# A hybrid decoder step on eight cores: contractions with 16 or 2 output rows spread over four column groups of the array

**Profiler page.** How to read it: one execution, slowest core, us unless ns; L and a number is a source line. 1 busy time by engine, 2 the same in 40 slices (tenths; PEclk the granted TensorE clock), 3 DMA queues, 4 the chain that set the end, 5 groups by cost and what they waited for, 6 DMA issues and landing times.

```text
span 2634.4 us, 39257 instructions; the slowest of 8 cores (2622.6 to 2634.4 us)
## 1 busy us (share of the span) xinstructions
PE 2556.0 (97%) x14552; PEld 1386.8 (53%) x14552; DVE 1021.4 (39%) x1994; ACT 721.5 (27%) x1401; POOL 150.9 (6%) x289
## 2 busy tenths in 40 slices
PE   4989999999999999999999999999999999999996
PEld 2444555554555555555555446555455545554553
DVE  4463125252545442232222144443244523442356
ACT  3453134343441112221101243331032202330133
POOL 0000000000000000000000000000000000000000
PEclk8999999999999999999999999999999999999998
DMA  7171353635446766676444334443444245332543
GB/s 198 29 187 26 56 108 77 151 82 144 89 99 155 174 161 168 164 165 145 72 68 94 87 56 81 66 73 53 74 79 71 47 72 89 66 67 49 96 83 144
DMA packets 85938, 261.01 MB, mean 99 GB/s; under 512 B 7956, under 2 KB 9620, under 8 KB 82278
## 3 DMA queue, kind: packets, MB, share of 16 engines
q0 software_dynamic: 41040, 148.98, 34.4%
q1 hardware_dynamic: 44712, 109.53, 12.2%
HBM read 361.45 MB, written 45.99 MB: 155 GB/s over the span
## 4 chain that ended last, share of the span: by engine, by line
PE 93%; DVE 2%; ACT 2%; issue 2%; DMA 1%; DVEq 0%; SPq 0%; ACTq 0%
PE ps L335 91%; PE ps L338 1%; DMA a_xb<-xp 1%; DVE a_z L361 0%; ACT a_junk L348 0%; ACT a_Ap L348 0%; ACT a_xno L348 0%; ACT a_xnp L348 0%; DVE a_npT L351 0%; DMA a_xb<-xo 0%; ACT sb_sb_st L348 0%; DVE a_Bp L636 0%; ACT a_S0b L348 0%; SPq L376 0%; DVE a_z L351 0%
## 5 line engine op out<-in xcount | busy, mean ns | idle before, releaser
L335 PE MATMUL ps<-a_nT,ring 128*128 128x385 bf16 (+4 forms) x4224 | 711.2, 328 | 0.3
L335 PE MATMUL ps<-a_n2T,ring 128*128 128x384 bf16 (+1 forms) x4224 | 689.2, 325 | 0.0
L335 PEld LDWEIGHTS ps<-a_nT,ring 128*128 128x128 bf16 x4224 | 414.3, 98 | 288.8 <-issue 6.2
L335 PEld LDWEIGHTS ps<-a_n2T,ring 128*128 128x128 bf16 x4224 | 409.0, 97 | 279.0 <-issue 0.2
L335 PE MATMUL ps<-ring,a_actb 128*128 128x512 bf16 x1584 | 342.5, 379 | 0.0
L376 POOL DMA_DIRECT2D ring<-wflat x284 | 150.0, 529 | 2408.2 <-PE ps L335 1375.8
L335 PEld LDWEIGHTS ps<-ring,a_actb 128*128 128x128 bf16 x1584 | 155.1, 98 | 186.4
L351 DVE TENSOR_TENSOR a_z<-a_z,ps 128x512 f32<-128x512 f32 x180 | 121.9, 687 | 287.0 <-PE ps L335 287.0
L361 DVE SCALAR_TENSOR_TENSOR a_gc<-a_gte,sb_sb_cst,a_gc 128x383 f32<-128x383 f32 (+3 forms) x352 | 182.5, 518 | 37.7 <-DVE a_gc L355 0.9
L355 DVE TENSOR_SCALAR a_gc<-a_gte,sb_sb_cst 128x383 f32<-128x383 f32 (+3 forms) x176 | 64.8, 368 | 333.6 <-ACT a_gte L348 328.9
L348 ACT ACTIVATE a_a_sb<-ps 128x384 bf16<-128x384 f32 x132 | 64.4, 488 | 468.9 <-PE ps L335 468.6
(11 more groups left out here) (138 smaller groups left out, 1772.8 us busy)
## 6 DMA issues: line engine op xcount, KB each, us to landing
ring<-wflat POOLq DMA_DIRECT2D x284, 512.0 KB, 5.8
a_S<-sgla SPq DMA_DIRECT2D x64, 512.0 KB, 5.5
o_glas<-a_S SPq DMA_DIRECT2D x64, 512.0 KB, 3.8
a_xb<-xo SPq DMA_DIRECT2D x9, 1024.0 KB, 6.0
a_z<-xo SPq DMA_DIRECT2D x9, 1024.0 KB, 15.4
y<-a_z SPq DMA_DIRECT2D x18, 512.0 KB, 3.1
a_xb<-xp SPq DMA_DIRECT2D x8, 1024.0 KB, 19.1
o_glap<-a_U SPq DMA_DIRECT2D x4, 512.0 KB, 3.1
```

The lines of the kernel that those rows point to most:

```text
L335: P.op("pe", lambda e: e.matmul(out, lhsT=lhsT, rhs=rhs, start=start, stop=stop), reads=r, writes=w)
```

**Starting point.**

| | before |
|---|---|
| time, median of 3 runs | 2636.92 us (2635.87 to 2638.91) |
| profiled execution, its own time | 2635.91 us |
| its span, slowest core (all cores 2622.6 to 2634.4) | 2634.4 us |
| TensorE matmul (PE) busy | 2556.0 us, 97%, 14552 matmuls |
| VectorE (DVE) busy | 1021.4 us, 39% |
| ScalarE (ACT) busy | 721.5 us, 27% |
| DMA, mean rate | 99 GB/s |

**Task.**

```python
n = rmsnorm(x, norm_mix_g)
proj = n @ w_in                                   # (B, L, IN_COLS)
cb, cc, ch, q, k, v, g, a_lr, gate_a, gate_b = jnp.split(proj, SPLIT_POINTS, axis=-1)
...
logit = (a_lr @ w_gate_up + b_gate)               # a_lr has GATE_RANK = 16 columns
logg = jax.nn.log_sigmoid(logit) / GATE_TAU
o, S = gla_chunked(q * GLA_DK ** -0.5, k, v, logg, gla_prev, chunk)
...
merged = jax.nn.sigmoid(gate_a) * y_a + jax.nn.sigmoid(gate_b) * y_b
h = x + merged @ w_o
n2 = rmsnorm(h, norm_ffn_g)
a, gt = jnp.split(n2 @ w_ffn_up, 2, axis=-1)
```

**Patch.** Where a group has 16 or 2 output rows, its 16 matmuls go in turn to four places: step kc writes the output partitions from 32 \* (kc mod 4), so that each of the four column groups of the array adds up four steps. The four float32 partial sums, in four partition ranges of one bank, are then added on VectorE. For `a_lr` that is a copy and three additions in place of a copy; for the 16-token V tile the same four operations in place of one copy on ScalarE; for the 2-token tile four additions to the residual in place of one.

```diff
+    O_VS = tA.off - 4096
...
+    vsum = AT("vsum", [64, 512], F32, O_VS)
...
+    def grp4(bank, M, N, lhs, rhs, reads):
+        for kc in range(KC):
+            j = kc % 4
+            mm(ps[32 * j:32 * j + M, bank, 0:N], lhs(kc), rhs(kc), kc < 4, kc >= KC - 4, reads, [PSB(bank)])
+
+    def sum4(bank, M, N, tmp, ktmp, out, kout):
+        cp(tmp, ps[0:M, bank, 0:N], [PSB(bank)], ktmp)
+        for j in range(1, 4):
+            o_, k_ = (out, kout) if j == 3 else (tmp, ktmp)
+            tt(o_, tmp, ps[32 * j:32 * j + M, bank, 0:N], ALU.add, ktmp + [PSB(bank)], k_)
...
     def alr_pre(hf):
         bank = dbank()
-        grp(bank, 16, 512, lambda kc: alrw[:, kc, :], lambda kc: npT[:, hf, kc, :], 16, ["alrw", ("npT", hf)])
-        cp(alrp[0:16, hf * 512:(hf + 1) * 512], ps[0:16, bank, :], [PSB(bank)], [("alrp", hf)])
+        grp4(bank, 16, 512, lambda kc: alrw[:, kc, :], lambda kc: npT[:, hf, kc, :], ["alrw", ("npT", hf)])
+        al_ = alrp[0:16, hf * 512:(hf + 1) * 512]
+        sum4(bank, 16, 512, al_, [("alrp", hf)], al_, [("alrp", hf)])
...
     def alr_own(i):
         t0, tn = NT_ALL[i]
         bank = dbank()
-        grp(bank, 16, tn, lambda kc: alrw[:, kc, :], lambda kc: nT[:, kc, t0:t0 + tn], 16, ["alrw"] + NTK)
-        cp(alr[0:16, t0:t0 + tn], ps[0:16, bank, 0:tn], [PSB(bank)], ["alr"])
+        grp4(bank, 16, tn, lambda kc: alrw[:, kc, :], lambda kc: nT[:, kc, t0:t0 + tn], ["alrw"] + NTK)
+        al_ = alr[0:16, t0:t0 + tn]
+        sum4(bank, 16, tn, al_, ["alr"], al_, ["alr"])
...
+            if ti == 0:
+                grp4(bank, n, 512, lambda kc: nT[:, kc, t0:t0 + n], lambda kc: blk[:, kc, :], rk + ["nT", ("nT", ti)])
+                sum4(bank, n, 512, vsum[32:32 + n, :], ["vsum"], vt[0:n, ti, :], [("vt", ti)])
+                yield
+                continue
...
+            j4 = 4 if k == 0 else 1
             for kc in range(KC):
-                mm(ps[0:n, bank, :], merged[:, kc, i0:i0 + n], blk[:, kc, :],
-                   kc == 0, kc == KC - 1, rk + [("merged", kc)], [PSB(bank)])
+                p0 = 32 * (kc % j4)
+                mm(ps[p0:p0 + n, bank, :], merged[:, kc, i0:i0 + n], blk[:, kc, :],
+                   kc < j4, kc >= KC - j4, rk + [("merged", kc)], [PSB(bank)])
             zs = zt[0:n, g * 512:(g + 1) * 512]
-            tt(zs, zs, ps[0:n, bank, :], ALU.add, [kz, PSB(bank)], [kz])
+            for j in range(j4):
+                tt(zs, zs, ps[32 * j:32 * j + n, bank, :], ALU.add, [kz, PSB(bank)], [kz])
```

**Forecast.** TensorE was taken to set the end, with 93% of the last-ending chain its work. A 33 us gain at the narrow matmuls less 7 us for additions left 26 us, so 2611 us, range 2602 to 2630 us.

**Outcome.** New time over old: 0.9917, so faster.

The changed kernel takes 2615.11 us (median of 3 runs, 2614.74 to 2615.91), before 2636.92 us. That is 21.8 us less, a ratio of 0.9917 with a 95% interval of 0.9894 to 0.9939. All eight cores are shorter: 2605.2 to 2613.6 us. In some executions, of the kernel before as well, the cores of one die showed a lower granted clock and the time was 6 to 19% longer; every time given here is the median of the other executions.

A forecast was written before the change was run, and what follows sets the result against it.

The forecast's parts named there:

- Side by side: At the narrow matmuls, four column groups run at the same time: about 17 us in place of 50.1 us, 33 us gained.
- Additions behind the early `a_lr` groups: Three more VectorE operations before the logits' matmuls cost about 2.5 us at each of two early groups, 5 us in all.
- The waits at the later `a_lr` groups: At the three later `a_lr` groups, interleaved with other work, 2 us of TensorE waits were allowed for.
- The cost of 7 us: Longer additions at the `a_lr` groups set against the gain: 5 us at the early ones plus 2 us at the later.
- the additions of the V tile and of the 2-token tile: At these two tiles the added VectorE work was claimed to lie off the chain, at 39% load; no cost was put down.
- The other side: At the narrow matmuls, streams do not overlap: 50.1 us stay, 7 us of additions show, 2644 us; slower by over 0.2%: chance 0.10.

**Why the prediction was right, and where its terms were off.**

**The main cause.** The kernel became faster because the four column groups of the array work at the same time. The 208 narrow matmuls take 13.6 us in place of 50.1 us, with as many matmuls, each as long as before where the clock was the same (379 and 380 ns at the V tile). With the same 16 steps and the same additions kept in one column group, the V tile kept its pace (14.5 us) and the kernel took 2643.03 us, slower than before by a ratio of 1.0032 (1.0018 to 1.0045). With two column groups the V tile took 7.6 us and with four 4.2 us. The Trainium skill, "TensorEngine Tiling (Array Packing)", Theoretical Speedup, gives up to four times for a small dimension of at most 32; this trace agrees, with 14.5 / 4.2 = 3.5 times.

**Side by side: right, and a little better than forecast.** The prediction put the narrow matmuls at about 17 us, to allow for weight loads and for filling the array. They took 13.6 us, close to a quarter of 50.1 us. The saving was 36.5 us where 33 us had been put down. A few us of that are the clock's and not the column groups': on the profiled core the second early `a_lr` group ran at a granted clock of 0.54 before (6.5 us) and of 1.00 after (1.04 us), and in one column group at 1.00 it took 3.6 us.

**Additions behind the early `a_lr` groups: right.** About 5 us were forecast. TensorE's two waits there rose from 0.9 to 3.3 us each, 4.8 us together. The waits at the later `a_lr` groups were put at 2 us and measured 1.7 us. With all additions of `a_lr` left out, the kernel took 2607.39 us, 7.7 us less than with them; its executions spread over 5.5 us, so that this agrees with the 6.5 us of these waits but doesn't fix them. The Trainium skill, "TensorEngine Tiling (Array Packing)", PSUM Bottleneck, says that tiling makes TensorE faster but not the emptying of PSUM. This trace agrees: the copy takes 0.68 us as before, and with the three additions the emptying even grew, to some 2.9 us.

**The cost of 7 us was the term that failed: it was about 15 us.** The sum held that only these waits stand against the gain. The time fell by 21.8 us where 36.5 us of matmul time were saved, so that 14.7 us stood against it. Besides the waits, three things did:

- The early logits' matmuls took 22.5 us in place of 19.3 us. They do the same work, but the granted clock behind the second early group was 0.50 (1.2 GHz) where it had been 1.00 (2.4 GHz) before, and four of these matmuls took 3.62 us in place of 1.85 us. Most of the rest was lost behind the first early group, where only the length of the matmuls shows it. TensorE had worked for 1.0 us in the second group in place of 6.5 us. It is hardly the longer wait: without the additions the wait was 0.9 us again and the logits stayed at 22.5 us, and with the additions but a single column group the wait was 3.3 us and the logits took 19.0 us (up to 20.5 us on other cores).
- The prediction said that the additions of the V tile and of the 2-token tile lie off the chain. For the 2-token tile that was wrong: in the last column block its statistics come later, and TensorE waits 1.4 us for the normalised rows. The output projection kept 9.0 of its 10.3 us.
- At the sample tokens' steps TensorE waits for the states that come by DMA and are cast on ScalarE (`a_S0b`). On the slowest cores this rose from 6.5 to 8.5 us, over all cores from 6.5 to 7.1 us before to 7.3 to 9.5 us after. With the additions kept but a single column group, it was 6.5 to 8.0 us. That TensorE comes to these steps sooner and the loads do not is argued from this and not shown; no run tried to change the loads.

Together: 36.5 us saved, and 4.8 + 1.7 + 3.2 + 1.4 + 2.0 us given back, with 0.7 us more of waiting for the attention's normalised output (`a_og`). That leaves 22.7 us, against 21.8 us measured and 20.8 us between the two profiled spans. That it comes so near is partly chance. The sum compares the slowest core of each kernel and leaves out two larger terms of the first stage that nearly cancel: waits for VectorE at the start (`a_xnp` and `a_npT`) that were 4.1 us shorter, and its 256 matmuls of `a_KDt` with `a_xnp`, which took 66.4 us in place of 62.5 us. Both differ as much between the cores of one run.

The two misses of the forecast, 3.5 us too little saved and some 8 us too little given back, point opposite ways. The mechanism was right; that the time came within 4 us of the forecast is in part luck.

**By part.** With only the `a_lr` groups put back the kernel took 2620.2 us. So the V tile and the 2-token tile bring some 15 us of their 20.6 us, and the `a_lr` groups some 5 us of their 16 us. The groups with other work queued behind them kept most of the gain, the ones that TensorE waits behind kept the least.

**The other side.** The case named for a slower kernel was that the streams do not overlap, at 2644 us. The run with one column group is that case, and took 2643.03 us.

**What to carry to other kernels.**

A contraction with few output rows can be cut along its contraction into four column groups, and took close to a quarter of TensorE's time here; what is kept of it depends on who waits for the sum. Count the additions in full where the next matmul reads the result, and look also for a normalisation that hangs on the narrow tile. After a shorter burst of TensorE's work the matmuls behind it may run at the lower clock, as the logits did here, so price them at the lower level's rows as well.

**What the runs showed of the hardware that was not expected.**

The steps of the four column groups need not alternate. With four steps in a row for each column group, the 64 matmuls of the V tile took 4.3 us against 4.2 us, and the kernel 2617.03 us against 2615.11 us. If a step held up all that stand behind it until its own column group is free, the first three of each row would have had to go one at a time at about 0.22 us each (14.5 us / 64). Sixteen steps would then have needed some 13 such paces, near 2.9 us, where a group took 1.07 us. The trace does not name the column group of a matmul, but its start times say more. In both orders the matmuls start in bunches of four, and within a bunch of the V tile they start 2 to 5 ns apart with alternating steps and 11 to 15 ns apart with four in a row, on all cores. That is about four times as far, as if the steps were handed on in program order, each 3 to 4 ns behind the one before, and every column group worked off its own (an estimate from these distances). Steps that had been put into alternating order on the way would start 2 to 5 ns apart. The Trainium skill, "TensorE: Matmul & The Clock Gate", The mechanism, says that matmuls start and end in program order. The 1.07 us and the 11 to 15 ns do not fit this across column groups, if the order in which they reach the array is that of the program, which the trace doesn't name.
